# Expert stage: twelve raw weight buffers with x moved to memory, and token rows as 4 KB halves

## The edit

Each of the twelve pieces has a raw buffer of its own. To make room, x (x_res) is written to memory after the last addition of "co" and read back after the last expert product; four buffers lie where x was. The gathered rows and the result rows are 4 KB halves of a token's row over 128 partitions (xg, y_sb) in place of 8 KB rows over 64, so that both take half the space, and two more buffers lie there and beside it. The indices are doubled to match, the rows are turned in 8 transposes of 128 x 128 in place of 16 of 64 x 64, and the weight rows of gate and up are taken in the order that this gives. SyncE asks for the pieces in the order in which they are used. The core of the diff:

```diff
-        e_raw = [at(f"e_raw{r}", [P, 2048], (0, 8, 16, 24, 32, 40, 120)[r]) for r in range(7)]
+        e_raw = [at(f"e_raw{r}", [P, 2048], kb) for r, kb in enumerate((0, 8, 16, 24, 32, 40, 136, 144, 152, 160, 120, 104))]
         e_hi = [at(f"e_hi{r}", [P, 2048], (48, 56, 64, 128, 182)[r], F32R) for r in range(5)]
         e_lo = [at(f"e_lo{r}", [P, 2048], (72, 80, 88, 174, 190)[r], F32R) for r in range(5)]
         h_t = at("h_t", [P, KT, T], 96)
-        xg = at("xg", [BLOCK, D], 96)
-        y_sb = at("y_sb", [BLOCK, D], 104)
+        xg = at("xg", [P, HALF], 96)
+        y_sb = at("y_sb", [P, HALF], 100)
...
+        x_rows = nc.dram_tensor("x_rows", (T, D), F32, kind="Internal").ap()
+        h_rows = nc.dram_tensor("h_rows", (2 * T, HALF), F32, kind="Internal").ap()
+        y_rows = nc.dram_tensor("y_rows", (4 * T, HALF), F32, kind="Internal").ap()
...
+        x_spilled, x_back, back_land_1 = x_land[0:3]
...
-        RAW = {0: 0, 1: 1, 2: 2, 3: 3, 4: 4, 5: 0, 6: 1, 7: 2, 8: 5, 9: 6, 10: 3, 11: 4}
-        RAW_LAST = {8: 0, 9: 1, 10: 2, 11: 3}
-        SLOT = {r: RAW[r] for r in range(12) if r not in RAW_ONLY}
+        SLOT = {0: 0, 1: 1, 2: 2, 3: 3, 4: 4, 5: 0, 6: 1, 7: 2, 10: 3, 11: 4}
...
+        def turned_rows(k):
+
+            return psx[2 + k][:, :].rearrange("p (k h s) -> p k h s", k=4, h=2)
+
+        def pair_half(k, s0):
+
+            return xt_pair[:, :, :].rearrange("p (h k) s -> p k h s", h=2)[:, 4 * k:4 * k + 4, :, s0:s0 + BLOCK]
+
+        def y_part(m):
+
+            half = m // 2
+            rows_ = slice(BLOCK * half, BLOCK * half + BLOCK)
+            other = slice(BLOCK - BLOCK * half, P - BLOCK * half)
+            return rows_, other, y_sb[rows_, 512 * (m % 2):512 * (m % 2) + 512]
...
-                    src = w[past:][one_e].rearrange("e (p k) f -> p (e k) f", k=KT)[:, 4 * q:4 * q + 4, :]
-                    dst = raw_at(b, r)[:, :].rearrange("p (k f) -> p k f", k=4)
+                    src = w[past:][one_e].rearrange("e (h p k) f -> p (e h) k f", h=2, p=P)[:, q // 2, 4 * (q % 2):4 * (q % 2) + 4, :]
+                    dst = e_raw[r][:, :].rearrange("p (k f) -> p k f", k=4)
...
+            def next_piece(b, r, e, past=0):
+
+                if r in RAW_ONLY:
+                    sp.wait_ge(e_used, used_count(b - 1, r))
                 else:
-                    sp.wait_ge(e_lo_done, split_count(b + 1, r - 7))
+                    sp.wait_ge(e_lo_done, split_count(b - 1, r))
                 expert_piece(b, e, r, past)
...
-                sp.dma_start(h_rows[t * P:(t + 1) * P, :], ffn_xs[t % 2][:, :]).then_inc(h_store[t % 2], 16)
-
-            for t, r in enumerate((0, 1, 2, 3, 4)):
-                gate_up_piece(0, r, 0)
-                if t < TT:
-                    store_rows(t)
-            down_piece(0, 8, 0)
-            for r in (5, 6, 7):
-                gate_up_piece(0, r, 0)
+                sp.dma_start(h_rows.rearrange("(t h) d -> t (h d)", h=2)[t * P:(t + 1) * P, :], ffn_xs[t % 2][:, :]).then_inc(h_store[t % 2], 16)
+
+            x_rows_v = x_rows.rearrange("(t p) d -> p t d", p=P)
+            for r in range(4):
+                expert_piece(0, 0, r)
+            for t in range(TT):
+                sp.wait_ge(bank_free[t], blocks)
+            sp.dma_start(x_rows_v, x_res[:, :, :]).then_inc(x_spilled, 16)
+            for t in range(TT):
+                store_rows(t)
+                if t < 2:
+                    expert_piece(0, 0, 4 + t)
+            sp.wait_ge(x_spilled, 32)
+            for r in (6, 7, 8, 9):
+                expert_piece(0, 0, r)
             sp.wait_ge(r_done, TT)
-            down_piece(0, 9, 0)
-            for r in range(8):
-                gate_up_piece(1, r, 1)
-            for r in (10, 11):
-                down_piece(0, r, 0)
-            for r in range(3):
-                gate_up_piece(2, r, 2)
-            with sp.Fori(0, NE - 3) as b:
-                for r in range(3, 8):
-                    gate_up_piece(b + 2, r, b, 2)
+            expert_piece(0, 0, 10)
+            next_piece(1, 0, 1)
+            sp.wait_ge(slot_summed, 2)
+            expert_piece(0, 0, 11)
+            for r in range(1, 8):
+                next_piece(1, r, 1)
+            with sp.Fori(0, NE - 2) as b:
+                for r in range(8):
+                    next_piece(b + 2, r, b, 2)
                 for r in range(8, 12):
-                    down_piece(b + 1, r, b, 1)
-                for r in range(3):
-                    gate_up_piece(b + 3, r, b, 3)
-            for r in range(3, 8):
-                gate_up_piece(LAST, r, LAST)
-            for b in (LAST - 1, LAST):
-                for r in range(8, 12):
-                    down_piece(b, r, b)
+                    next_piece(b + 1, r, b, 1)
+            for r in range(8, 12):
+                next_piece(LAST, r, LAST)
...
+            sp.wait_ge(e_used, n_more * 12 + 12 * NE)
+            sp.dma_start(x_res[:, :, :], x_rows_v).then_inc(x_back, 16)
             sp.wait_ge(experts_done, 1)
-            y_of = y_rows.rearrange("(k t p) d -> t p k d", k=2, p=P)
+            y_of = y_rows.rearrange("(k t p h) d -> t p k (h d)", k=2, p=P, h=2)
...
+            pool.wait_ge(slot_high, 2)
...
-                    bounds_check=T - 1, oob_is_err=False).then_inc(xg_land, 16)
+                    bounds_check=2 * T - 1, oob_is_err=False).then_inc(xg_land, 16)
...
-                for k in range(KT):
-                    ins = pe.transpose(psx[2 + k // 8][:, BLOCK * (k % 8):BLOCK * (k % 8) + BLOCK],
-                                       xg[:, k:D:KT], ident[0:BLOCK, 0:BLOCK])
+                for k in range(KT // 2):
+                    ins = pe.transpose(psx[2 + k // 4][:, P * (k % 4):P * (k % 4) + P], xg[:, k:HALF:KT // 2], ident[:, :])
...
-            act.activation(slots[BLOCK:P, :, 0:2], got[:, :, 0:2], ACT.Copy, bias=float(OUT_OF_RANGE)).then_inc(slot_high, 1)
+            act.activation(slots[BLOCK:P, :, 0:2], got[:, :, 0:2], ACT.Copy, scale=2.0,
+                           bias=float(2 * OUT_OF_RANGE + 1)).then_inc(slot_high, 1)
...
-                    act.activation(y_sb[:, 512 * m:512 * m + 512], psd[m][BLOCK:P, :], ACT.Copy).then_inc(y_low_out, 1)
+                    rows_, other, y_m = y_part(m)
+                    act.activation(y_m, psd[m][other, :], ACT.Copy).then_inc(y_low_out, 1)
...
-                    dve.tensor_tensor(xt_pair[:, 8 * k:8 * k + 8, BLOCK:P],
-                                      psx[2 + k][:, :].rearrange("p (k s) -> p k s", k=8),
-                                      xt_pair[:, 8 * k:8 * k + 8, 0:BLOCK].bitcast(F32), ALU.subtract).then_inc(xg_out, 1)
+                    dve.tensor_tensor(pair_half(k, BLOCK), turned_rows(k), pair_half(k, 0).bitcast(F32),
+                                      ALU.subtract).then_inc(xg_out, 1)
...
+            dve.wait_ge(x_back, 32)
```

More of the change, by code:

```diff
@@ L46 @@
 BLOCK = 64
+HALF = D // 2
 MAX_MORE = (2 * T - 1) // BLOCK
@@ L200, in layer @@
         fold = small("fold", [P, BLOCK])
-        take_idx = small("take_idx", [BLOCK, 4], I32)
-        put_idx = small("put_idx", [BLOCK, 4], I32)
+        take_idx = small("take_idx", [P, 4], I32)
+        put_idx = small("put_idx", [P, 4], I32)
         tok_f = small("tok_f", [P, TT, 2, 2])
@@ L259, in layer @@
         assert low[0] <= 112.0, low
-        h_rows = nc.dram_tensor("h_rows", (T, D), F32, kind="Internal").ap()
-        y_rows = nc.dram_tensor("y_rows", (2 * T, D), F32, kind="Internal").ap()
+        x_rows = nc.dram_tensor("x_rows", (T, D), F32, kind="Internal").ap()
+        h_rows = nc.dram_tensor("h_rows", (2 * T, HALF), F32, kind="Internal").ap()
+        y_rows = nc.dram_tensor("y_rows", (4 * T, HALF), F32, kind="Internal").ap()
         x_land = [sem(f"x_land{t}") for t in range(TT)]
@@ L306, in layer @@
         more_done, route_consts = sem("more_done"), sem("route_consts")
-        e_land = [sem(f"e_land{r}") for r in range(7)]
+        e_land = w_land + [sem(f"e_land{r}") for r in range(4, 12)]
+        x_spilled, x_back, back_land_1 = x_land[0:3]
         e_hi_done, e_lo_done, e_used = sem("e_hi_done"), sem("e_lo_done"), sem("e_used")
@@ L317, in layer @@
         back_land = [sem(f"back_land{t}") for t in range(TT)]
-        back_land_1, f_add, f_sq, f_out = (sem(s) for s in ("back_land_1", "f_add", "f_sq", "f_out"))
+        f_add, f_sq, f_out = (sem(s) for s in ("f_add", "f_sq", "f_out"))
         h_store = [sem(f"h_store{r}") for r in range(2)]
@@ L358, in is_last_down, with landed @@
             return r >= 8 and isinstance(b, int) and b == LAST
[L360 to L364, removed]
         def slot_at(b, r):
             return SLOT_LAST[r] if is_last_down(b, r) else SLOT[r]
[L369 to L383, removed]
+        def landed(b, r):
+            return b * 16 + (16 + (32 * blocks if r < 4 else 0))
         def split_count(b, r, more=False):
@@ L498, in expert_piece @@
                     w, q = (w_gate, w_up)[r // 4][0], r % 4
```

(46 more changed lines are left out.)

## The program it belongs to

```python
# h = rmsnorm(x); each token takes 1 of 4 groups and 2 of that group's 8 experts
g_sel = argmax(h @ w_group + b_group)
top_p, top_local = top_k(softmax(e_logits of that group), 2)
gates = p_g * top_p / top_p.sum(-1)
for e in range(32):                       # on the rows of the tokens that chose e
    a = silu(xb @ w_gate[e]) * (xb @ w_up[e])     # 2048 x 512 each
    y = a @ w_down[e]                             # 512 x 2048
x = x + sum over the token's two experts of gate * y
out = rmsnorm(x, final_norm_g)
```

## The kernel as it stood

| | |
|---|---|
| time, median of 3 | 2550.5 us (2547.7 to 2553.53) |
| the profiled execution: span | 2546.4 us |
| TensorE (PE) busy | 2345.7 us, 92% |
| VectorE (DVE) busy | 1550.4 us, 61% |
| ScalarE (ACT) busy | 1223.4 us, 48% |
| HBM read, written | 570.01 MB, 25.17 MB |

### Its profile

The page is one execution under the profiler, slowest core; times in us unless marked ns, Lnnn a source line. Parts: engine busy times, 40 slices in busy tenths (PEclk is TensorE's granted clock), DMA queues, the critical chain, the costliest instruction groups (busy, mean ns, idle before and its releaser), DMA issues.

```text
span 2546.4 us, 31377 instructions
## 1 busy us (share of the span) xinstructions
PE 2345.7 (92%) x11118; PEld 1853.3 (73%) x11118; DVE 1550.4 (61%) x1753; ACT 1223.4 (48%) x1398; POOL 281.1 (11%) x171
## 2 busy tenths in 40 slices
PE   8999999899999999999997599999989999999981
PEld 8888688667889998887886466666666666666650
DVE  4232576554335543226344588888888888888875
ACT  5121333453323442225242377676667776677661
POOL 0000000000000000000000113222222222222220
PEclk9999999999999999999999699999999999999995
DMA  5333133103325564232224399999999999999985
GB/s 196 92 97 99 42 99 94 55 25 135 115 92 155 174 182 132 92 97 82 89 82 165 127 390 406 408 396 406 395 394 401 405 398 399 402 402 399 407 352 220
DMA packets 137006, 579.27 MB, mean 227 GB/s; under 512 B 18104, under 2 KB 20336, under 8 KB 82416
## 3 DMA queue, kind: packets, MB, share of 16 engines
q1 hardware_dynamic: 131824, 561.67, 59.2%
q0 software_dynamic: 5120, 16.79, 2.0%
HBM read 570.01 MB, written 25.17 MB: 234 GB/s over the span
## 4 chain that ended last, share of the span: by engine, by line
PE 61%; DMA 17%; DVE 12%; issue 6%; ACT 4%; DVEq 0%; SPq 0%; ACTq 0%; POOL 0%; POOLq 0%
PE psd L725 37%; DMA e_raw<-in_w_gate_dram 9%; DMA e_raw<-in_w_down_dram 7%; DVE e_lo L2050 5%; PE psx L1114 3%; PE psd L1142 3%; PE psx L1115 3%; ACT e_hi L1519 2%; DVE y_sb L2173 1%; PE psx L1099 1%; PE psd L1017 1%; PE psd L1019 1%; PE psd L1018 1%; PE psx L1033 1%; PE psx L1034 1%
## 5 line engine op out<-in xcount | busy, mean ns | idle before, releaser
L2050 DVE TENSOR_TENSOR e_lo<-e_raw,e_hi 128x2048 fp32r<-128x2048 f32 x320 | 720.6, 2285 | 140.0 <-ACT e_hi L1519 138.9
L1519 ACT ACTIVATE e_hi<-e_raw 128x2048 fp32r<-128x2048 f32 x320 | 602.2, 1912 | 89.2 <-DMA e_raw<-in_w_gate_dram 65.7
L1629 DVE TENSOR_TENSOR w_lo<-w_raw,w_hi 128x1024 fp32r<-128x1024 f32 (+1 forms) x240 | 291.0, 1213 | 553.8 <-ACT w_hi L1192 553.7
L1192 ACT ACTIVATE w_hi<-w_raw 128x1024 fp32r<-128x1024 f32 (+1 forms) x240 | 252.0, 1050 | 681.3 <-PE psd L725 643.4
L1114 PE MATMUL psx<-e_hi,xt_pair 128*128 128x512 f32 x1024 | 429.5, 419 | 67.4 <-DVE e_lo L2050 61.6
L1115 PE MATMUL psx<-e_lo,xt_pair 128*128 128x512 f32 x1024 | 417.1, 407 | 0.0
L1114 PEld LDWEIGHTS psx<-e_hi,xt_pair 128*128 128x128 f32 x1024 | 203.3, 198 | 141.9 <-DVE e_lo L2050 94.7
L663 POOL DMA_INDIRECT y_rows<-y_sb,put_idx x32 | 208.1, 6504 | 593.5 <-DVE y_sb L2173 593.5
L1142 PE MATMUL psd<-e_raw,he 128*128 128x512 f32 x512 | 234.4, 601 | 3.6 <-DVE y_sb L2173 3.6
L1115 PEld LDWEIGHTS psx<-e_lo,xt_pair 128*128 128x128 f32 x1024 | 203.2, 198 | 41.0
L725 PE MATMUL psd<-act_hi,w_hi 128*128 128x512 f32 x576 | 224.2, 389 | 0.0
(11 more groups left out here) (326 smaller groups left out, 3239.1 us busy)
## 6 DMA issues: line engine op xcount, KB each, us to landing
e_raw<-in_w_gate_dram SPq DMA_DIRECT2D x128, 1024.0 KB, 11.6
e_raw<-in_w_up_dram SPq DMA_DIRECT2D x128, 1024.0 KB, 7.8
e_raw<-in_w_down_dram SPq DMA_DIRECT2D x128, 1024.0 KB, 10.1
w_raw<-in_w_in_dram SPq DMA_DIRECT2D x72, 512.0 KB, 3.6
w_raw<-in_w_ckv_dram SPq DMA_DIRECT2D x64, 512.0 KB, 3.7
w_raw<-in_w_out_dram SPq DMA_DIRECT2D x32, 512.0 KB, 3.6
w_raw<-in_w_cq_dram SPq DMA_DIRECT2D x32, 512.0 KB, 3.6
w_raw<-in_w_co_dram SPq DMA_DIRECT2D x32, 512.0 KB, 3.7
```

The source lines that it names most:

```text
L1192: act.activation(w_hi[j % 2][:, :, 0:w], w_raw[j % 4][:, :, 0:w], ACT.Copy).then_inc(hi_done, 1)
L1519: act.activation(e_hi[n][:, :], raw_at(b, r)[:, :], ACT.Copy).then_inc(e_hi_done, 1)
L1629: dve.tensor_tensor(w_lo[j % 2][:, :, 0:w], w_raw[j % 4][:, :, 0:w], w_hi[j % 2][:, :, 0:w].bitcast(F32), ALU.subtract).then_inc(lo_done, 1)
L2050: dve.tensor_tensor(e_lo[n][:, :], raw_at(b, r)[:, :], e_hi[n][:, :].bitcast(F32), ALU.subtract).then_inc(e_lo_done, 1)
```

## On the chip

The edit saved 1.4% of the run time.

The changed kernel takes 2513.73 us (median of 4 runs, 2510.72 to 2517.26) against 2551.93 us before on the same chip: ratio 0.9856, interval 0.9842 to 0.9869, some 37 us faster by the ratio. The profiled execution has a span of 2510.9 us (2546.4 before).

The account below looks back on a forecast made before the run. The prediction took the DMA to bound the kernel in the expert stage. An earlier DMA end and a longer tail, -12.5 + 4 = -8.5 us, gave 2542 us, range 2525 to 2557.

Parts of the forecast that it names:

- The step that failed: Expert stage, 1460 to 2474 us: the DMA, 1.01 busy at 401 GB/s, cannot be sped up by deeper buffering.
- bytes and transposes: Expert stage: no weight bytes saved; halved row transposes save TensorE under a microsecond per expert, hidden by the DMA.
- The stock of 4.6 pieces: Before the first expert: twelve buffers hold 15 weight pieces instead of 10.4, so the DMA ends about 12.5 us earlier.
- the spill: Before the experts: writing x, 4.2 MB, about 10.5 us of DMA, delays norm tile and first expert some 11 us, in idle time.
- the tail: Kernel end: reading x back, 4.2 MB, slows the put and the first read back, costing about 4 us.
- the way to slower: Spill holds stores 25 us, saturation starts late, stock's gain is eaten, tail costs 6 us: 2558 us; slower 0.23.
- the sum: Whole kernel: 12.5 us gained by earlier DMA end, 4 us lost at the end, together -8.5 us.

## Looking back

### Why the prediction was wrong

The forecast was 2542 us, 8.5 us less than before; measured were 2513.73 us, some 37 less. The main cause of the measured gain is the half rows: gathering a block's token rows as 4 KB halves into 128 partitions in place of 8 KB rows into 64 ends a slow stretch of the DMA, once per expert. With that part alone the kernel took 2510.33 us (ratio 0.9835), with all the rest alone 2545.32 us (0.9975), and with the whole change 2513.73 us.

- **The step that failed: that the DMA, 1.01 busy at 401 GB/s, was at a rate that the change could not raise.** The direction was right, the size was not. I took an average rate at full busy share for a ceiling. In slices of 1 us the kernel before already ran at about 418 GB/s outside the gathers and fell to 238 and 287 inside one. Over 27 gathers of the expert stage, the 5 us from the first row packet moved 336 GB/s; with the half rows alone, 419. That is 5 x (1 - 336/419) = 1.0 us per gather, about 30 us for the 30 gathers that fall into the saturated stage, of the 35.7 us by which the last expert product comes earlier with the half rows alone (2456.7 against 2492.4 us). The rest is not accounted for.
- **The half rows were costed only as bytes and transposes.** Not a byte of weights was to be saved, and under a microsecond of TensorE per expert: both are true, and both miss what the rows did to the weights in flight. A weight packet of 8 KB took 492 ns on average beside a gather, 309 to 315 ns otherwise.
- **It is neither the smaller packet nor the order of the weights alone; where the rows land is what is left.** Two gathers of 4 KB halves into the same 64 partitions left the 5 us at 333 GB/s and the time at 2555.27 us; the new order of weight rows alone gave 332 GB/s and 2549.86 us. What counts in it is not separated. With 32 real rows per block on average, the rows wrote some 32 partitions before and some 64 after, and only then any in the upper half; and one transfer had 128 indices in place of 64, which no run tested by itself. The Trainium skill, page "SBUF — State Buffer", section "Door 1: The DMA port swizzle", says that partitions 0 to 63 reach only half of the SBUF's DMA ports. By that rule a gather into 64 partitions crowds ports that the weights also use; the runs agree (332 to 336 against 419 GB/s), but which ports were crowded no run here shows. The run that sent whole rows to every second of 128 partitions was bound by TensorE (2717.46 us), and its 32 rows on average still lay in the lower half: it does not answer.
- **The stock of 4.6 pieces, 12.5 us: half of it was lost again.** By 1460 us the changed kernel had loaded some 5 pieces more (16.7 against 11.6, counted in packets), as forecast; the forecast had 15 against 10.4, the latter without a piece that is loaded before 1360 us. From 1460 to 1500 us it moved 321 against 385 GB/s: at the end of two waits for a buffer, of 5.5 and 6.9 us, nothing was left in flight. 2.7 pieces of lead, 7 us, were left.
- **Of the spill and the tail, the tail was sized right.** The fourth tile of the norm was to come 11 us later, and the first expert with it. The first expert does start 9.1 us later, out of idle DMA time, but 3.9 us of that had come about before the norm; the spill held the fourth tile up by 4.5 us. The tail is 4.6 us longer (4 forecast): the put takes 9.18 us beside the read of x, and 3.22 us in the kernel with the half rows alone. Of the 2558 us given for the way to slower, only the 6 us of the tail have a figure behind them.
- **For the buffers the sum came out nearly as forecast, in part by luck.** -8.5 us was worked out for them; alone they gave 6 us. But half of the stock was lost, and the rate of the stage rose from 401 to 404 GB/s, which the forecast had excluded. On top of the half rows they show nothing: against the half rows alone the whole change was 3.4 us slower in one comparison and 3.9 us faster in the other. In the profiled runs its last product comes 6.2 us earlier, counted from the start of the norm (1081.7 against 1087.9 us), and its tail is 5.8 us longer (58.6 against 52.8 us).

Left open: some weight packets take 0.65 us and more in the stretch from 5 to 17 us behind a gather's first packet, in this stage 212 and 203 of them with seven buffers (old and half rows), 62 and 45 with twelve. Their time above 311 ns, spread over the 16 DMA engines, is 9.4 and 8.0 us with seven buffers, 2.5 and 1.9 us with twelve. By this estimate they are enough for the 3 GB/s that the buffers add to the stage (404 against 401, 419 against 416; some 6.5 us of 900). Why they are slow, and why fewer are with twelve buffers, nothing shows.

### What to carry to other kernels

A DMA share of 1.0 is no proof of the full rate: look at GB/s in slices of a microsecond, and ask what is in flight where the rate dips. A small gather can cost more through what it slows than through its own bytes: here 1.0 us beside the 0.63 us that 0.26 MB take at 418 GB/s. Try landing its rows in both halves of the 128 partitions. And more buffers on a stream that is already saturated brought little: half of the head start went into waits behind the first expert, and the room for the buffers was paid for with a longer tail.

### What the hardware showed

- A gather of some 0.26 MB (16.8 MB over 32 gathers and 32 puts) cost the DMA about 1.0 us beyond its bytes when its rows of 8 KB went to the first of 64 partitions (336 GB/s over 5 us), and nothing that shows when half rows went to both halves of 128 (419 GB/s).
- The put, which reads as many rows from 64 partitions, did no such harm: in the kernel before the 5 us from its first row packet move 421 to 430 GB/s in each of 28 puts. The slowing was seen beside the gather's writes alone.
- With the half rows and twelve buffers the DMA of this one core moved 414 to 422 GB/s through the expert stage, over 900 us 419, gathers and puts among the weights.
